# A chunk inverse's 16x16 diagonal blocks: built on VectorE instead of TensorE in a two-block kernel

### What is the reference?

```python
def time_step(state, inp):
    rt, wt, ktt, vt, kht, at = inp
    sk = jnp.einsum('bhvk,bhk->bhv', state, kht)
    state = (state * wt[:, :, None, :]
             - sk[..., None] * (at * kht)[:, :, None, :]
             + vt[..., None] * ktt[:, :, None, :])
    return state, jnp.einsum('bhvk,bhk->bhv', state, rt)
...
_, y = lax.scan(time_step, state0, (tm(r), tm(w), tm(kt), tm(v), tm(kh), tm(a)))
```

### Which lines change?

The inverses of all 16x16 diagonal blocks (32 matrices x 4 blocks = 128) are built on VectorE, one block in each partition: the blocks are gathered by masks and turned by a 32x32 transpose, doubled from 1 to 16 by broadcast multiplies and reductions along the free axis, turned back, and placed into the inverse and its transpose by VectorE and ScalarE. TensorE keeps levels 16 and 32. The masking of gram stays on VectorE and is interleaved with the new steps; the masks of `m` for the two levels go from VectorE to GpSimd, whose additions of the identity fall away. The gram matmul of `bet` computes one of its two column halves. A `fill` of 22 projection matmuls stands where TensorE waits for the blocks; the levels' fills go from 5 x 2 to 2 x 2.

```diff
-LEVELS = (2, 4, 8, 16, 32)
+LEVELS = (16, 32)
+BASE = 16
...
-for _name, _n in ([(f"level{_i}", 2) for _i in range(len(LEVELS))]
+for _name, _n in ([("base", 22)] + [(f"level{_i}", 2) for _i in range(len(LEVELS))]
...
+    def place(op, d, *args, **options):
+
+        for n in range(2):
+            out = inv[:, n, :, :, 32 * d:32 * d + 32].rearrange("p c j (x e) -> p (c j) x e", x=2)
+            ins = op(out, k.base_back[:, n, :, :].rearrange("p e (x c) -> p c x e", x=2), *args, **options)
+        return ins
+
     @block.tensor
     def _(pe):
         pe.wait_ge(sem.keys_ready, past.keys_ready + 1)
@@ -1756,7 +1767,8 @@
                     for b, src in enumerate((bet, kap)):
                         h = HALVES[n ^ b]
                         out = k.ps[h, gram_bank[c] + b, j * P:(j + 1) * P].rearrange("p (q t) -> p q t", q=2)
-                        ins = nc.tensor.matmul(out, src[h, j, t], ar[h, j, :, t], start=True, stop=True)
+                        q = slice(1 - b, 2)
+                        ins = nc.tensor.matmul(out[:, q, :], src[h, j, t], ar[h, j, q, t], start=True, stop=True)
             ins.then_inc(sem.gram_done, 1)
 
         pe.wait_ge(sem.gram_masked, past.gram_masked + 2)
@@ -1771,40 +1783,39 @@
                     h = HALVES[n ^ b]
                     ins = turn(nc, k, k.ps[h, 6 + b, spot(j)], src[h, j, times(2)], h)
         ins.then_inc(sem.kb_turned, 1)
+        pe.wait_ge(sem.gram_masked, past.gram_masked + NC)
+        y.fill(pe, "base")
         pe.wait_ge(sem.kb_stored, past.kb_stored + 1)
-        pe.wait_ge(sem.gram_masked, past.gram_masked + NC)
...
             if n:
                 pe.wait_ge(sem.level_done, past.level_done + 2 * (n - 1) + g + 1)
             else:
-                pe.wait_ge(sem.inv_t_ready, past.inv_t_ready + 2 * g + 2)
+                pe.wait_ge(sem.base_placed, past.base_placed + 2)
...
+        y.store(act, "base")
+        act.wait_ge(sem.base_back, past.base_back + 1)
+        place(nc.scalar.activation, 1, ACT.Copy, scale=k.const("in_half_32")[:, 1:2]).then_inc(sem.base_placed, 1)
...
     @block.gpsimd
     def _(pool):
-        ident = k.const("ident_64").rearrange("p (o c) -> p o c", o=1).broadcast_to([P, N_M, CHUNK])
-        pool.wait_ge(sem.inv_in, past.inv_in + 1)
-        for c in range(NC):
-            nc.gpsimd.tensor_tensor(inv[:, c, 0, :, :], inv[:, c, 0, :, :], ident, ALU.add).then_inc(sem.inv_ready, 1)
-        for c in range(NC):
-            pool.wait_ge(sem.inv_t_in, past.inv_t_in + c + 1)
-            nc.gpsimd.tensor_tensor(inv[:, c, 1, :, :], gram[:, c, 0, :, 0, :], ident, ALU.add).then_inc(sem.inv_t_ready, 1)
+        pool.wait_ge(sem.keys_ready, past.keys_ready + 1)
+        nc.gpsimd.memset(k.base_inv[:, :, :], 0.0).then_inc(sem.base_cleared, 1)
+        pool.wait_ge(sem.base_cleared, past.base_cleared + 1)
+        nc.gpsimd.memset(k.base_inv[:, :, :].rearrange("p i j -> p (i j)")[:, 0::BASE + 1], 1.0).then_inc(sem.base_cleared, 1)
+        pool.wait_ge(sem.m_stored, past.m_stored + 1)
+        for n in range(len(LEVELS)):
+            nc.gpsimd.tensor_tensor(all16(block_m[:, n % 2, :, :, :]), all16(m[:, :, :, :]), every(f"level_{LEVELS[n]}"),
+                                    ALU.mult).then_inc(sem.block_ready, 1)
 
     @block.vector
     def _(dve):
-        dve.wait_ge(sem.m_stored, past.m_stored + 1)
-        neg = k.const("neg_level_1").rearrange("p (o q c) -> p o q c", o=1, q=1).broadcast_to([P, NC, N_M, CHUNK])
-        nc.vector.tensor_tensor(inv[:, :, 0, :, :], m[:, :, :, :], neg, ALU.mult).then_inc(sem.inv_in, 1)
+        links = itertools.count(past.base_chain + 1)
+        half_32, half_16 = k.const("in_half_32"), k.const("in_half_16")
 
         def mask(c):
             dve.wait_ge(sem.gram_done, past.gram_done + c + 1)
-            for b, (name, out) in enumerate((("bet_masks", sem.inv_t_in), ("kap_masks", sem.gram_masked))):
-                masks = k.const(name).rearrange("p (o q c) -> p o q c", o=1, q=2).broadcast_to([P, N_M, 2, CHUNK])
-                nc.vector.tensor_tensor(gram[:, c, b, :, :, :],
-                                        k.ps[:, gram_bank[c] + b, :].rearrange("p (j q t) -> p j q t", j=N_M, q=2),
-                                        masks, ALU.mult).then_inc(out, 1)
-
-        def level_block(n):
-            nc.vector.tensor_tensor(all16(block_m[:, n % 2, :, :, :]), all16(m[:, :, :, :]), every(f"level_{LEVELS[n]}"),
-                                    ALU.mult).then_inc(sem.block_ready, 1)
-
+            for b in range(2):
+                q = slice(1 - b, 2)
+                masks = k.const("kap_masks").rearrange("p (o q c) -> p o q c", o=1, q=2).broadcast_to([P, N_M, 2, CHUNK])
+                ins = nc.vector.tensor_tensor(gram[:, c, b, :, q, :],
+                                              k.ps[:, gram_bank[c] + b, :].rearrange("p (j q t) -> p j q t", j=N_M, q=2)[:, :, q, :],
+                                              masks[:, :, q, :], ALU.mult)
+            ins.then_inc(sem.gram_masked, 1)
+
+        diag, turned, neg, x = k.base_diag, k.base_turned, k.base_neg, k.base_inv
+        flat = lambda t: t[:, :, :].rearrange("p i j -> p (i j)")
+        own = lambda d: all16(m[:, :, :, 32 * d:32 * d + 32])
+        dve.wait_ge(sem.m_stored, past.m_stored + 1)
+        nc.vector.tensor_scalar(diag[:, :, :], own(0), half_32[:, 0:1], None, ALU.mult).then_inc(sem.base_chain, 1)
         mask(0)
+        dve.wait_ge(sem.base_chain, next(links))
+        nc.vector.scalar_tensor_tensor(diag[:, :, :], own(1), half_32[:, 1:2], diag[:, :, :], ALU.mult, ALU.add).then_inc(sem.base_chain, 1)
+        dve.wait_ge(sem.base_chain, next(links))
+        nc.vector.transpose(turned[:, :, :].rearrange("p e (o r) -> p e o r", o=2),
+                            diag[:, :, :].rearrange("p c (o e) -> p e o c", o=2)).then_inc(sem.base_chain, 1)
         mask(1)
-        level_block(0)
+        dve.wait_ge(sem.base_chain, next(links))
+        nc.vector.tensor_scalar(neg[:, :, :], turned[:, :, 0:BASE], k.const("neg_half_16")[:, 0:1], None, ALU.mult).then_inc(sem.base_chain, 1)
+        dve.wait_ge(sem.base_chain, next(links))
+        nc.vector.scalar_tensor_tensor(neg[:, :, :], turned[:, :, BASE:], k.const("neg_half_16")[:, 1:2], neg[:, :, :],
+                                       ALU.mult, ALU.add).then_inc(sem.base_chain, 1)
         mask(2)
+        dve.wait_ge(sem.base_chain, next(links))
+        dve.wait_ge(sem.base_cleared, past.base_cleared + 2)
+        nc.vector.tensor_copy(flat(x)[:, BASE::2 * BASE + 2], flat(neg)[:, 1::2 * BASE + 2]).then_inc(sem.base_chain, 1)
         mask(3)
+        dve.wait_ge(sem.base_chain, next(links))
+        product, half = k.base_products[:, :], k.base_half[:, :]
+        n = 2
+        while n < BASE:
+            tops = range(0, BASE, 2 * n)
+            for left in (True, False):
+                for a in tops:
+                    old, new = slice(a, a + n), slice(a + n, a + 2 * n)
+                    part = half[:, a * n // 2:a * n // 2 + n * n].rearrange("p (i j) -> p i j", i=n)
+                    if left:
+                        one = neg[:, old, new].rearrange("p k (i o) -> p i o k", o=1)
+                        two = x[:, old, old].rearrange("p k (o j) -> p o j k", o=1)
+                    else:
+                        one = x[:, new, new].rearrange("p i (o k) -> p i o k", o=1)
+                        two = part.rearrange("p k (o j) -> p o j k", o=1)
+                    out = part if left else x[:, new, old]
+                    at = a * n * n // 2
+                    cube = product[:, at:at + n ** 3].rearrange("p (i j k) -> p i j k", i=n, j=n)
+                    ins = nc.vector.tensor_tensor(cube, one.broadcast_to([P, n, n, n]), two.broadcast_to([P, n, n, n]), ALU.mult)
+                ins.then_inc(sem.base_chain, 1)
+                dve.wait_ge(sem.base_chain, next(links))
+                for a in tops:
+                    old, new = slice(a, a + n), slice(a + n, a + 2 * n)
+                    part = half[:, a * n // 2:a * n // 2 + n * n].rearrange("p (i j) -> p i j", i=n)
+                    at = a * n * n // 2
+                    cube = product[:, at:at + n ** 3].rearrange("p (i j k) -> p i j k", i=n, j=n)
+                    ins = nc.vector.tensor_reduce(part if left else x[:, new, old], cube, AX.X, ALU.add)
+                ins.then_inc(sem.base_chain, 1)
+                dve.wait_ge(sem.base_chain, next(links))
+            n *= 2
+        for t in range(2):
+            src = x[:, :, :] if t else x[:, :, :].rearrange("p r e -> p e r")
+            for d in range(2):
+                ins = nc.vector.tensor_scalar(k.base_out[:, t, :, d * BASE:(d + 1) * BASE], src, half_16[:, d:d + 1], None, ALU.mult)
+        ins.then_inc(sem.base_chain, 1)
+        dve.wait_ge(sem.base_chain, next(links))
+        nc.vector.transpose(k.base_back[:, :, :, :].rearrange("p n e c -> p (n e c)"),
```

(45 more changed lines are left out.)

### Where does the old version spend its time?

How to read it: one execution, slowest core, us unless ns; L and a number is a source line. 1 busy time by engine, 2 the same in 40 slices (tenths; PEclk the granted TensorE clock), 3 DMA queues, 4 the chain that set the end, 5 groups by cost and what they waited for, 6 DMA issues and landing times.

```text
span 2009.9 us, 26844 instructions
## 1 busy us (share of the span) xinstructions
PE 1695.1 (84%) x12123; PEld 1156.6 (58%) x12123; DVE 528.2 (26%) x975; ACT 319.6 (16%) x637; POOL 41.5 (2%) x79
## 2 busy tenths in 40 slices
PE   8998999999999996766666699999999866675666
PEld 6885877887888852212222188878888322221223
DVE  5786872633021120000000035231012100000002
ACT  2332313312211020000000042212011100000001
POOL 0010100100000000000000001000000000000000
PEclk9999999999999997778787899999999987778888
DMA  7798745203345779999999942133475899999996
GB/s 258 250 373 346 299 184 180 104 3 126 126 168 226 297 292 428 433 432 429 431 431 431 419 173 86 41 129 127 166 309 214 376 435 429 431 432 429 433 429 285
DMA packets 89735, 582.39 MB, mean 290 GB/s; under 512 B 12152, under 2 KB 14992, under 8 KB 69520
## 3 DMA queue, kind: packets, MB, share of 16 engines
q1 hardware_dynamic: 80464, 530.16, 64.7%
q0 software_dynamic: 6912, 50.33, 6.4%
q10 hardware_dynamic: 2240, 0.11, 0.1%
HBM read 579.54 MB, written 1.05 MB: 289 GB/s over the span
## 4 chain that ended last, share of the span: by engine, by line
PE 49%; DMA 33%; DVE 1%; issue 1%; ACT 1%
PE ps L1308 13%; DMA expert_slots<-in_w_exp_up 12%; DMA expert_slots<-in_w_exp_down 11%; DMA expert_slots<-in_w_exp_gate 10%; PE ps L2484 9%; PE ps L2121 8%; PE ps L2134 4%; PE ps L2159 3%; PE ps L1311 1%; PE ps L1789 1%; PE ps L2468 1%; PE ps L1801 1%; PE ps L1807 1%; PE ps L1759 1%; PE ps L1551 1%
## 5 line engine op out<-in xcount | busy, mean ns | idle before, releaser
L2484 PE MATMUL ps<-expert_slots,gathered 128*32 128x512 f32 x2048 | 322.6, 790 | 200.9 <-DMA expert_slots<-in_w_exp_up 111.8
L2484 PEld LDWEIGHTS ps<-expert_slots,gathered 128*32 128x32 f32 x2048 | 77.8, 139 | 435.8 <-issue 213.5
L1308 PE MATMUL ps<-h,ring 128*128 128x256 f32 x1216 | 275.5, 382 | 0.0
L1308 PEld LDWEIGHTS ps<-h,ring 128*128 128x128 f32 x1216 | 227.5, 190 | 37.0 <-issue 4.5
L2630 DVE TENSOR_TENSOR gate_up_rows<-silu_rows,ps 128x512 f32<-128x512 f32 x16 | 11.0, 688 | 749.8 <-issue 623.9
L2484 PE MATMUL ps<-expert_slots,gate_up_turned 128*32 128x512 f32 x1008 | 143.1, 719 | 75.6 <-DMA expert_slots<-in_w_exp_down 68.8
L2121 PE MATMUL ps<-h,ring 128*128 128x256 f32 x768 | 166.7, 379 | 0.0
L2121 PEld LDWEIGHTS ps<-h,ring 128*128 128x128 f32 x768 | 145.9, 190 | 19.8
L262 PE MATMUL ps<-u,ring 128*128 128x256 f32 x640 | 145.3, 382 | 0.0
L2484 PEld LDWEIGHTS ps<-expert_slots,gate_up_turned 128*32 128x32 f32 x1008 | 34.7, 128 | 172.9 <-issue 85.9
L262 PEld LDWEIGHTS ps<-u,ring 128*128 128x128 f32 x640 | 119.9, 190 | 20.4 <-issue 3.0
(11 more groups left out here) (468 smaller groups left out, 1635.8 us busy)
## 6 DMA issues: line engine op xcount, KB each, us to landing
expert_slots<-in_w_exp_up SPq DMA_DIRECT2D x32, 4096.0 KB, 33.3
expert_slots<-in_w_exp_down SPq DMA_DIRECT2D x28, 4096.0 KB, 33.7
expert_slots<-in_w_exp_gate SPq DMA_DIRECT2D x28, 4096.0 KB, 33.4
ring<-in_w_in SPq DMA_DIRECT2D x31, 2048.0 KB, 8.9
ada_ring<-in_w_ada POOLq DMA_DIRECT2D x48, 1024.0 KB, 7.5
ring<-in_w_gate SPq DMA_DIRECT2D x12, 2048.0 KB, 8.0
expert_slots<-in_w_exp_gate SPq DMA_DIRECT2D x8, 2048.0 KB, 8.6
ring<-in_w_branch SPq DMA_DIRECT2D x6, 2048.0 KB, 7.8
```

Of the source, the lines that this page charges most:

```text
L1308: ins = nc.tensor.matmul(k.ps[:, IN_BANK[t], 0:S], slab[:, j, c:c + w], k.h[:, j, :], start=j == 0, stop=j == ND - 1)
L2484: ins = nc.tensor.matmul(k.ps[r, bank, :], left[:, at + j, r], rows[:, i, :], start=at + j == 0, stop=last and j == 3)
```

### How fast was the old version?

| what | value |
|---|---|
| measured time, median of 3 | 2015.9 us (2015.23 to 2017.32) |
| span of the profiled execution | 2009.9 us |
| TensorE, VectorE, ScalarE, GpSimd busy | 84%, 26%, 16%, 2% |
| 384 to 398 us, before the levels, layer 1: TensorE busy, VectorE busy | 13.02 and 10.59 of 14 us |
| 398 to 432 us, the levels: TensorE busy, VectorE busy, granted clock | 33.37 and 14.54 of 34 us, 1.00 |
| 432 to 552 us, chunks and projections: TensorE busy | 120.00 of 120 us |
| 552 to 712 us, gates, merge, output: TensorE busy, DMA share | 160.00 of 160 us, 0.58 |
| 712 to 1150 us, experts: TensorE busy, DMA share | 300.38 of 438 us, 0.98 |
| 1238 to 1272 us, the levels of layer 2: TensorE busy | 34.00 of 34 us |

### What was predicted before the run?

The prediction took TensorE to bound the kernel where the change acts: a gain of 17.4 us per layer, 35 for both, less 3 for GpSimd's masks and handovers, gave 1984 us, between 1975 and 1999.

### Faster or slower?

Run time went down by 1.5%.

The changed kernel took 1984.02 us (median of 4, 1981.55 to 1986.98) against 2015.57 us for the kernel before (4 runs, 2014.73 to 2017.32): a ratio of 0.985, 95% interval 0.9834 to 0.9865, or 27 to 33 us less. The profiled execution has a span of 1982.6 us.

The account below looks back on a forecast made before the run.

Parts of the forecast that it names:

- TensorE bounds the stage, and a microsecond gained there reaches the end: In the recurrence: TensorE is busy nearly throughout, so each microsecond taken off its path shortens the kernel, once per layer.
- The removed levels, 20.6 us per layer: TensorE's recurrence: levels 2, 4 and 8, from 398.63 to 419.27, fall away; levels 16 and 32 keep their 11.7 us.
- The VectorE chain, 20.4 us estimated: Serial VectorE work from the stored m: blocks ready near 408.7, first rhs near 420.5, 10.5 us earlier than before.
- gram masks: Part of the VectorE chain: four pairs of masks, about 4.3 us, at 0.68 and some 0.4 each.
- gathering and turning: Part of the VectorE chain, on the blocks: 3.0 us for three 512-wide, two 256-wide and one tiny operation.
- doubling: Part of the VectorE chain: 8.1 us, 24 operations of at most 64 elements and four of 512.
- widening, turning back and placing: End of the VectorE chain: 4.0 us, four operations at 0.35, one 128x1024 at 1.23, two at 0.68.
- The fill of 22 matmuls, 6.9 us per layer moved into the wait: TensorE's wait for the blocks: 16 more projection matmuls (32 records) done by then, 6.9 us less behind the recurrence.
- The 3 us taken off for GpSimd's masks and imperfect handovers: Off the 35 us gain for both layers: 3 for GpSimd's masks running beside VectorE and for imperfect handovers.
- The way to slower, strided and broadcast operations at half rate: VectorE chain takes 41 us, first rhs at 441; loses 10, keeps 6.9 per layer, about 2022 us; slower had chance 0.04.

### Why was the prediction right?

**The main cause.** The kernel was some 31 us faster because TensorE's path through the recurrence lost levels 2, 4 and 8, and because projection matmuls that TensorE owed anyway fill half of the time in which VectorE now builds the blocks (9.76 of 19.4 us in layer 1). With the three levels taken out of the kernel before and nothing put in their place, it took 1981.03 us (ratio 0.9831); the changed kernel, which does their work on VectorE, took 1984.02 (0.985). The halved gram masks, which VectorE works off on the way to the blocks, should add a smaller part: about 1.0 us a pair where two full ones at 0.68 would take 1.4, an estimated 1.4 us per layer that no run tested.

**TensorE bounds the stage, and a microsecond gained there reaches the end: held.** The stage from the stored m to the first gate matmul shrank by 18.0 and 14.7 us, 32.7 together; the measured medians differ by 31.6.

**The removed levels, 20.6 us per layer: held.** Without them the kernel before lost 17.8 and 17.0 us in this stage, against 20.6 less the 2.6 us of matmuls that their fills had done.

**The VectorE chain, 20.4 us estimated: it took 19.4 in layer 1 and 21.3 in layer 2.** It is the term on the path: with its doubling steps run a second time the levels began 7.0 us later, and the kernel took 2000.39 us instead of 1984.02. Its parts, estimated (with 1.0 us for waits between steps on top) and measured in layer 1 (waits included): gram masks 4.3 and 4.0; gathering and turning 3.0 and 4.0; doubling 8.1 and 6.9; widening, turning back and placing 4.0 and 4.9. That the errors cancelled is luck. The small products and reductions were priced by a row of 64 elements (0.225 us), and those of 8 elements took some 0.10 each back to back. Against that stood two slow operations in the gathering, the 512-element products at 1.03 to 1.08 us (priced 0.68), and ScalarE's half of the placing: two operations, 2.27 us together, ended a microsecond after VectorE's two, and the sum had left them out.

**The fill of 22 matmuls, 6.9 us per layer moved into the wait: held to the tenth.** The remainder behind the chunks fell from 58 records and 12.52 us to 26 and 5.61. With the fill cut to 6 matmuls the changed kernel took 1999.96 us, and with the same 16 matmuls added to the first level of the kernel before nothing changed (ratio 0.9999, 0.9989 to 1.001). The moved work gains nothing by being early; it gains because it stands where TensorE would wait.

**The 3 us taken off for GpSimd's masks and imperfect handovers: of the right size, and all of it in layer 2.** Layer 1 gained 18.0 us where 17.4 was summed; layer 2 gained 3.4 us less than layer 1. Of these, 1.8 us are the chain's first tensor_scalar, a mask of 128x512, which took 2.33 us instead of 0.49 because it waited for GpSimd's mask, started within 0.05 us of it; with the masks started later it took 0.49 us in both layers, though other operations then waited instead. Another 1.5 us are TensorE's clock, read from the windows of the changed kernel in layer 2 (stretch and its length, busy time of each engine, granted clock, DMA share and GB/s):

```profile
1235.20:1236.40 1.20, 1.17 (x33) 1.13 (x33) 0.00 (x0) 0.00 (x0) 0.00 (x0) 1.00 0.05 14
1236.40:1238.00 1.60, 1.60 (x8) 0.90 (x10) 0.00 (x0) 0.70 (x2) 0.00 (x0) 0.65 0.00 0
1238.00:1240.50 2.50, 2.50 (x54) 2.50 (x54) 0.00 (x0) 0.88 (x2) 0.00 (x0) 0.54 0.00 0
1240.50:1243.00 2.50, 2.50 (x94) 2.50 (x91) 1.02 (x1) 0.00 (x0) 0.00 (x0) 1.00 0.02 7
```

After a wait of 1.9 us for the blocks the granted clock fell to near 0.5, the 1.2 GHz level, for some 4 us: the level's two matmuls of fill took 1.48 us instead of 1.06, the next 32 products 1.90 instead of 1.08, the 16 after them 0.76 instead of 0.47. The clock was not among the reasons given for the 3 us, so that their size came out right is in part luck.

**The way to slower, strided and broadcast operations at half rate: it did not come.** Some ran at about two thirds of the rate of plain ones (1.03 to 1.08 us against 0.68), the many small ones were faster than assumed, and the chain as a whole stayed within a microsecond of the estimate.

### What carries over to other kernels?

When work is moved from the bounding engine to another one, price the new serial chain up to the operation that ends last on any engine, and fill the hole that it leaves on the bounding engine with work it owes anyway: here that fill was worth about half of the gain, and the same fill without a hole was worth nothing. A chain on VectorE beside GpSimd work has to be read operation by operation, since an operation that waits for GpSimd shows as a long one. Errors of 15 to 33% in the parts of such a sum can cancel, so compare each part with the trace before the next use of its price.

### What did the runs show of the hardware?

- VectorE waits for a whole GpSimd instruction rather than running slower beside it. A scalar_tensor_tensor with two operands in SBUF took 0.74 us alone and 1.43 to 1.55 beside GpSimd; an 8-element copy took 0.17 alone and 1.26 beside it, ending at 400.98 us, just after the first of GpSimd's two masks (1.99 us from 398.96); the gram masks, which read one operand from PSUM, kept about 1.0 us a pair either way. When the two engines start within 0.05 us, either can be the one that waits: in layer 1 VectorE's tensor_scalar took 0.49 us and GpSimd's pair 4.70, in layer 2 it was 2.33 and 4.14, against 3.95 for the pair when it started apart. Which came first is read from these lengths alone, since VectorE's record starts first in both layers. The Trainium skill, "SBUF — State Buffer", section "Who interferes with whom", says that a VectorE instruction with two SBUF inputs contends with a GpSimd instruction that reads SBUF, and that the port pair which the two share is an exclusive lock. The traces agree for the scalar_tensor_tensor and the first products (0.40 us alone, 1.34 beside GpSimd); the copy and the tensor_scalar, which stream one tensor from SBUF, waited as well.
- Operations of 512 elements with strided operands were slower than plain ones: products 1.03 to 1.08 us and a 32x32-block transpose 1.05 to 1.09, while a mask of 512 elements took 0.68 and a transpose of 1024 contiguous elements only 1.25. That GpSimd is not the reason is shown; the stride as the reason is only argued, since no run changed it.
- The length of a wait on TensorE does not decide by itself whether the granted clock falls. The same wait of 1.9 us left it at 1.00 in layer 1 of the changed kernel and was followed by some 4 us near 0.5 in layer 2; a wait of 3.12 us, in layer 1 with GpSimd's masks started later, left it at 1.00 as well. With the large fill in the kernel before, TensorE waited 1.6 us before the levels of both layers, and the clock fell in layer 2 only, early in that fill. After the longest waits, 8.8 us with the fill cut to 6 matmuls and 8.9 with the doubling run twice, it was at 0.50 when the levels began in both layers. What decides it after the short ones stays open.
